# The second pass's first norm beside the first pass's output projection

**Profiler page.** How to read it: one execution, slowest core, us unless ns; L and a number is a source line. 1 busy time by engine, 2 the same in 40 slices (tenths; PEclk the granted TensorE clock), 3 DMA queues, 4 the chain that set the end, 5 groups by cost and what they waited for, 6 DMA issues and landing times.

```text
span 1405.5 us, 24852 instructions; the slowest of 8 cores (1379.4 to 1405.5 us)
## 1 busy us (share of the span) xinstructions
PE 1050.9 (75%) x7800; PEld 586.5 (42%) x7800; DVE 634.1 (45%) x1414; ACT 617.5 (44%) x988; POOL 532.6 (38%) x449
## 2 busy tenths in 40 slices
PE   0189896699982278698888999998219867868784
PEld 0144343444441233244555664443115445445552
DVE  0155536622286276742223323227616445535554
ACT  2246656632242344447888993224213323333240
POOL 2036322443395398802023124329432213313223
PEclk9999897689996599899999999999559989988998
DMA  9987959977999999999999756789979978879644
GB/s 228 152 112 126 191 127 154 130 151 87 119 171 169 181 202 131 132 123 116 111 112 109 103 90 169 104 120 162 224 243 305 281 167 228 243 199 244 124 88 78
DMA packets 122139, 221.60 MB, mean 158 GB/s; under 512 B 12588, under 2 KB 72012, under 8 KB 121432
## 3 DMA queue, kind: packets, MB, share of 16 engines
q0 software_dynamic: 92480, 127.02, 66.7%
q1 hardware_dynamic: 18408, 48.21, 11.2%
q10 hardware_dynamic: 11056, 44.04, 9.9%
HBM read 273.03 MB, written 89.06 MB: 258 GB/s over the span
## 4 chain that ended last, share of the span: by engine, by line
PE 50%; DMA 13%; issue 12%; DVE 9%; POOL 8%; ACT 5%; POOLq 1%; DVEq 1%; another core or an unknown queue 0%; ACTq 0%; SPq 0%
PE psall L130 28%; PE psall L1351 8%; PE psall L128 6%; DMA y<-screp,effi 5%; POOL ACC L153 4%; PE psall L1377 4%; PE psall L133 4%; DMA ring<-w_ada 3%; DMA X<-x 3%; ACT PL L150 2%; DVE PL L153 1%; POOL PL L153 1%; DVE PL L163 1%; POOL X L153 1%; DVE ACC L153 1%
## 5 line engine op out<-in xcount | busy, mean ns | idle before, releaser
L150 ACT ACTIVATE PL<-psall 128x1024 bf16<-128x1024 f32 x224 | 211.5, 1058 | 22.0 <-PE psall L130 21.5
L130 PE MATMUL psall<-ring,hT 128*128 128x512 bf16 x768 | 181.6, 387 | 0.0
L128 PE MATMUL psall<-X,PL 128*128 128x129 bf16 x1792 | 151.7, 229 | 20.9 <-DVE ACC L163 9.5
L130 PE MATMUL psall<-hT,ring 128*128 128x512 bf16 x640 | 150.0, 389 | 0.8 <-ACT ACC L173 0.8
L1388 POOL DMA_INDIRECT y<-PL,effi x32 | 47.5, 1485 | 257.1 <-DVE PL L1383 148.8
L128 PEld LDWEIGHTS psall<-X,PL 128*128 128x128 bf16 x1792 | 108.8, 101 | 75.6 <-issue 73.3
L153 DVE TENSOR_TENSOR PL<-psall,PL 128x512 f32<-128x512 f32 x64 | 44.0, 691 | 142.5 <-PE psall L130 135.7
L130 PEld LDWEIGHTS psall<-ring,hT 128*128 128x128 bf16 x768 | 73.9, 99 | 80.1 <-issue 5.1
L130 PE MATMUL psall<-ACC,KR 64*128 64x256 bf16 x896 | 93.4, 285 | 12.5 <-ACT PL L150 8.3
L150 ACT ACTIVATE PL<-psall,cpkb 128x512 bf16<-128x512 f32 x64 | 43.5, 687 | 132.4 <-PE psall L130 132.4
L130 PEld LDWEIGHTS psall<-hT,ring 128*128 128x128 bf16 x640 | 63.7, 100 | 79.2 <-issue 8.3
(11 more groups left out here) (198 smaller groups left out, 1973.9 us busy)
## 6 DMA issues: line engine op xcount, KB each, us to landing
X<-x SPq DMA_DIRECT2D x32, 512.0 KB, 15.8
ring<-w_in POOLq DMA_DIRECT2D x14, 1024.0 KB, 37.9
ewb<-ew_gate POOLq DMA_DIRECT2D x14, 1024.0 KB, 34.5
ewb<-ew_up POOLq DMA_DIRECT2D x14, 1024.0 KB, 32.2
ewb<-ew_down POOLq DMA_DIRECT2D x28, 512.0 KB, 28.1
ring<-w_ada POOLq DMA_DIRECT2D x12, 1024.0 KB, 37.3
ACC<-ewb ACTq DMA_DIRECT2D x5, 2048.0 KB, 22.0
X<-ewb ACTq DMA_DIRECT2D x3, 3072.0 KB, 22.2
```

The lines of the kernel that those rows point to most:

```text
L128: return self.add('pe', lambda e: e.matmul(out, lhsT, rhs, start=start, stop=stop, skip_group_check=True), [lhsT, rhs], [out])
L130: return self.add('pe', lambda e: e.matmul(out, lhsT, rhs, start=start, stop=stop), [lhsT, rhs], [out])
L150: return self.add('act', lambda e: e.activation(out, in_, func, **kw), ins, outs)
```

**Starting point.**

- time, median of 3: 1408.43 us (1401.08 to 1410.16)
- profiled execution: 1407.04 us; span 1405.5 us on the slowest core (core 4), 1379.4 to 1405.5 us over the cores
- busy share of the span: TensorE 75%, VectorE (DVE) 45%, ScalarE (ACT) 44%, GpSimd (POOL) 38%
- chain that ended last: PE 50%, DMA 13%, issue 12%, DVE 9%, POOL 8%, ACT 5%

**Task.**

```python
def _layer(x, mod, lp, lambda_init, rope, ctx_k, ctx_v):
    h = _modulate(_rmsnorm(x, lp['norm1_g']), shift1, scale1)
    z = h @ lp['w_in']                       # q | k | v | pooling channels | gate logits
    q, k = _rmsnorm(q), _rmsnorm(k)          # per 64-wide head half; rotary on the latent pass only
    o = _diff_attention(q, k_all, v_all, lam)
    attn_out = _rmsnorm(o, lp['subln_g']) * (1.0 - lambda_init) @ lp['w_br_attn']
    pool_out = _pool_mixer(p, ...) @ lp['w_br_pool']
    merged = g[..., 0, :] * attn_out + g[..., 1, :] * pool_out
    x = x + gate1[:, None, :] * (merged @ lp['w_out'])
    h2 = _modulate(_rmsnorm(x, lp['norm2_g']), shift2, scale2)
    return x + gate2[:, None, :] * _hier_moe(h2, lp), k, v     # top 1 of 4 groups, top 2 of its 4 experts
```

**Patch.** The identity is the first load of its queue, ahead of the first weights. `norm_T` is split into `norm_pre` (squares, scale, transposes) and `norm_ev` (evictions), and `norm_pre(0)` of pass 0 stands ahead of the first modulation matmuls. In pass 0, `out_norm2` loads each tile of the next input two steps after the same tile's matmuls, norms it three steps later (N1) and transposes and evicts it one step after that (N2); it returns after 8 steps, and its remaining steps, with both halves of the router, run inside the first 12 steps of the projection of pass 1. The logits' transposes go to xn and not to hT. The rotary tables are made in the first steps of that `out_norm2`, in mixT; the cached keys go to PL, and are loaded from step 9 of the projection. Every third rotary add moves from GpSimd to DVE. Two of the four conversions inside `out_norm2` of pass 0 go to the projection of pass 1. The zero fills are reordered so that fill q serves the experts with e % 4 == q; the loads of those with e % 4 == 0 wait for fill 0 alone, the others for fills 1 to 3. The bf16 weights of the third expert are loaded after the second expert's rows were asked for, not in the last steps of pass 1.

```diff
+    S.dma('pool', ident[:], ident_d[:, :], 'ident')
     W = WRing(S, ring, units)
...
-    cload(ident[:], ident_d[:, :], 'ident', q='pool')
...
+    def norm_pre(blk):
+        banks = [4 * blk + i for i in range(4)]
+        for t in range(4):
+            tile = blk * 4 + t
+            if t == 0:
+                for t2 in range(4):
+                    S.act(KR[:, 8320 + (t2 % 2) * 1024:8320 + (t2 % 2 + 1) * 1024], x1[:, tile + t2, :], AF.Square,
+                          accum_out=ss[:, tile + t2:tile + t2 + 1])
+                rms_stat(tile, 4)
+            sl = tile % 2
+            S.ts('dve', xn[sl][:], x1[:, tile, :], rstd[:, tile:tile + 1], None, ALU.mult, None)
+            for c in range(8):
+                bv = PSb[banks[c // 2]].rearrange("p (c t) -> p c t", c=2)
+                S.tr(bv[:, c % 2, t * 128:(t + 1) * 128], xn[sl][:, c * 128:(c + 1) * 128], ident[:])
+
+    def norm_ev(blk, aT, shT):
+        for c in range(8):
+            bv = PSb[4 * blk + c // 2].rearrange("p (c t) -> p c t", c=2)
+            dst = hT[:, c, blk * 512:(blk + 1) * 512]
+            if c % 2 == 0:
+                S.act(dst, bv[:, c % 2, :], AF.Identity, bias=shT[:, c:c + 1], scale=aT[:, c:c + 1])
+            else:
+                S.ts('dve', dst, bv[:, c % 2, :], aT[:, c:c + 1], shT[:, c:c + 1], ALU.mult, ALU.add)
+
+    norm_pre(0)
...
-        rankp = PS[7][:, 0:64]
+        rankp = PS[6][:, 256:320]
...
+            if p == 0:
+                yield
...
-            S.tt('dve', zc, cnt[:].rearrange("p (q k) -> p q k", q=4), bc(dtab[:, 89:93], [128, 4, 4]), ALU.mult)
+            S.tt('dve', zc, cnt[:].rearrange("p (k q) -> p q k", k=4), bc(dtab[:, 89:93], [128, 4, 4]), ALU.mult)
...
-                    in_=zt, in_offset=None)), [zidx[:, q:q + 1], zt], (), (), [('h2z', q)], dma='zf')
+                    in_=zt, in_offset=None)), [zidx[:, q:q + 1], zt], (), (), [('h2z', q)], dma='zf' if q == 0 else 'zg')
...
+    mixq = mixT[:].rearrange("p g t -> p (g t)").bitcast(F32)
+    ropet = [[mixq[:, ti * 1024 + k * 512: ti * 1024 + (k + 1) * 512].rearrange("p (t d) -> p t d", t=8) for k in range(2)]
+             for ti in range(2)]
+
+    def rope_table(ti):
+        Cg, Sg = ropet[ti]
+        gb_ = (gq_b, gk_b)[ti]
+        S.tt('pool', Cg, cosb, gb_.rearrange("p (o d) -> p o d", o=1).to_broadcast([128, 8, 64]), ALU.mult)
+        g4 = gb_.rearrange("p (a s d) -> p a s d", a=2, s=2)
+        for sidx in range(2):
+            for a_ in range(2):
+                c0 = a_ * 32 + sidx * 16
+                S.tt('pool', Sg[:, :, c0:c0 + 16], sinb[:, :, c0:c0 + 16],
+                     g4[:, a_, 1 - sidx, :].rearrange("p (o d) -> p o d", o=1).to_broadcast([128, 8, 16]), ALU.mult)
...
+            if p == 0 and s_ < 2:
+                rope_table(s_)
             if p == 0 and s_ in C_AT:
                 conv(*convs.pop(0), after=())
...
-            S.act(KR[:, 8320 + (t % 2) * 1024:8320 + (t % 2 + 1) * 1024], xs, AF.Square, accum_out=ss[:, t:t + 1])
...
             bv = PSb[4 + t % 2].rearrange("p (k s) -> p k s", k=8)
             for c in range(8):
                 S.tr(bv[:, c, :], hb8[:, t, c * 128:(c + 1) * 128], ident[:])
-            S.cp('act', hT[:, :, t * 128:(t + 1) * 128], bv)
+            S.cp('act', xn[t % 2][:].rearrange("p (k s) -> p k s", k=8), bv)
 
         def RT(t):
             for kc in range(8):
-                S.mm(lgp[:, t, 0:20], hT[:, kc, t * 128:(t + 1) * 128], rw[:, kc, :], kc == 0, kc == 7)
-
-        for s_ in range(11):
+                S.mm(lgp[:, t, 0:20], xn[t % 2][:, kc * 128:(kc + 1) * 128], rw[:, kc, :], kc == 0, kc == 7)
...
+        xnb = [KR[:, 9344 + i * 1024:10368 + i * 1024] for i in range(2)]
+
+        def N1(t):
+            S.act(KR[:, 8320:9344], x1[:, t, :], AF.Square, accum_out=ss[:, t:t + 1])
+            rms_stat(t, 1)
+            S.ts('dve', xnb[t % 2], x1[:, t, :], rstd[:, t:t + 1], None, ALU.mult, None)
+
+        def N2(t):
+            bv = PSb[7].rearrange("p (c t) -> p c t", c=8)
+            for c in range(8):
+                S.tr(bv[:, c, :], xnb[t % 2][:, c * 128:(c + 1) * 128], ident[:])
+            for c in range(8):
+                dst = hT[:, c, t * 128:(t + 1) * 128]
+                if c % 2 == 0:
+                    S.act(dst, bv[:, c, :], AF.Identity, bias=modT2[:, c, 1:2], scale=a1T2[:, c, 1:2])
+                else:
+                    S.ts('dve', dst, bv[:, c, :], a1T2[:, c, 1:2], modT2[:, c, 1:2], ALU.mult, ALU.add)
...
+        def step(s_):
             if 0 <= s_ - 2 < 8:
                 HB(s_ - 2)
+            if p == 0 and 0 <= s_ - 5 < 8:
+                N1(s_ - 5)
             if s_ < 8:
                 MM(s_)
...
             if 0 <= s_ - 2 < 8:
                 TR(s_ - 2)
+            if p == 0 and 0 <= s_ - 6 < 8:
+                N2(s_ - 6)
             if s_ < 8:
                 PM(s_)
+            if p == 0 and 0 <= s_ - 2 < 8:
+                t = s_ - 2
+                S.dma('sp', x1[:, t, :], x[1024 + t * 128: 1152 + t * 128, :], ('xl', t))
             mid(s_)
-            if p == 1 and s_ == 8:
-                L_bf(2)
             if 0 <= s_ - 3 < 8:
                 RT(s_ - 3)
             if s_ == 6:
-                r0 = router(p, 0)
-            if 6 <= s_ <= 9:
-                next(r0)
-            if s_ == 9:
-                for _ in r0:
+                rt[0] = router(p, 0)
+            if 6 <= s_ <= (9 if p == 1 else 13):
+                next(rt[0], None)
+            if s_ == 9 and p == 1:
+                for _ in rt[0]:
                     pass
+            if p == 0:
+                if s_ == 11:
+                    rt[1] = router(p, 1)
+                if 11 <= s_ <= 19:
+                    next(rt[1], None)
+
+        for s_ in range(8 if p == 0 else 11):
+            step(s_)
+        if p == 0:
+            return step
         if p == 1:
             S.dma('sp', g1b[:], g2row[1:2, :].to_broadcast([128, 1024]), 'g1b', kin=[('g2row', 1, 0), ('g2row', 1, 512)])
         for _ in router(p, 1):
             pass
...
-    def run_pass(p):
+    def run_pass(p, tail=None):
         nseq, L = (4, 256) if p == 0 else (1, 1024)
-        if p == 1:
-            xload(1)
+        if p == 0:
+            for blk in range(2):
+                if blk == 1:
+                    norm_pre(blk)
+                norm_ev(blk, a1T2[:, :, p], modT2[:, 0:8, p])
+            late_consts()
+
+        ckb = PLb[:, 0:4096].rearrange("p (j c) -> p j c", j=4)
+
+        def cache_load():
             S.dma('sp', g1b[:], g1row[0:1, :].to_broadcast([128, 1024]), 'g1b', kin=[('g1row', 0), ('g1row', 512)])
-        norm_T(a1T2[:, :, p], modT2[:, 0:8, p])
-        if p == 0:
-            late_consts()
-        else:
             for jt in range(4):
-                S.dma('pool', mixT[:, jt, :], ck[jt * 128:(jt + 1) * 128, :], ('ckl', jt))
+                S.dma('pool', ckb[:, jt, :], ck[jt * 128:(jt + 1) * 128, :], ('ckl', jt))
                 S.dma('pool', vtok[:, 8 + jt, :, 0:128],
                       cv[jt * 128:(jt + 1) * 128, :].rearrange("p (h e) -> p h e", h=8), ('vtc', jt))
...
-                S.tt('pool', t1, t1, t2, ALU.add)
+                S.tt('dve' if n % 3 == 2 else 'pool', t1, t1, t2, ALU.add)
                 S.tt('pool', g8(qkb[b2]), g8(t1), rsb, ALU.mult)
 
         def qk_E3(n):
-            if p == 1 and n % 6 == 1:
+            if p == 1 and n % 4 == 1:
...
-            bk = 6 + (n % 2)
+            bk = (4 if p == 1 and n < 10 else 6) + (n % 2)
...
         for s_ in range(NQK + 4):
             if s_ < NQK:
                 qk_M(s_)
+            if p == 1 and s_ < 12:
+                tail(s_ + 8)
+            if p == 1 and s_ == 9:
+                cache_load()
...
-                    S.tr(bv[:, h, :], mixT[:, jt, h * 128:(h + 1) * 128], ident[:])
+                    S.tr(bv[:, h, :], ckb[:, jt, h * 128:(h + 1) * 128], ident[:])
...
-        out_norm2(p, wtmp)
+        return out_norm2(p, wtmp)
...
-    C_AT = (1, 3, 5, 7)
+    C_AT = (1, 4)
...
-        h2keys += [('h2z', q) for q in range(5)]
+        h2keys.append(('h2z', 4))
+        hz = [('h2z', q) for q in range(4)]
...
                     out=HI[b][0:n, :], in_=zrow[:, :] if n == 8 else h2slot[r0:r0 + n, :])) for n in ns],
-                      (), [HI[b]], h2keys, dma=('hs', b))
...
         hs_load(srcs[1])
+        L_bf(2)
         L_bf(3)
         L_bf(4)
...
-    run_pass(0)
-    run_pass(1)
+    run_pass(1, run_pass(0))
...
-    dtab[:, 85:89] = 2080.0 * (4 * np.arange(4)[None, :] + quarter) + (part - 32 * quarter)
+    dtab[:, 85:89] = 2080.0 * (np.arange(4)[None, :] + 4 * quarter) + (part - 32 * quarter)
```

More of the change, by code:

```diff
@@ L552, in ada_gate, with rms_stat @@
         store(0, gb[:, c0:c0 + 512])
+    def rms_stat(t0, n):
+        S.act(rstd[:, t0:t0 + n], ss[:, t0:t0 + n], AF.Ln, bias=EPS, scale=1.0 / 1024.0)
+        S.act(rstd[:, t0:t0 + n], rstd[:, t0:t0 + n], AF.Exp, scale=-0.5)
+    def norm_pre(blk):
```

(25 more changed lines are left out.)

**Predicted.** The prediction took the boundary of the passes to wait on a chain, not an engine. Boundary 65 - 12 - 18 = 35 us, then 1408 - 35 - 9 - 4 = 1360 us; it predicted 1361 us, range 1340 to 1383.

**After the run.** The kernel now needs 2.2% more time.

The kernel after takes 1441.95 us (median of 4 runs, 1435.74 to 1461.90), beside 1408.85 us for the kernel before in the same comparison: a ratio of 1.0218, interval 1.0173 to 1.0263. It is slower by 2.2%, where 1361 us were forecast. The profiled execution took 1435.74 us; its span is 1434.1 us on core 4 (1414.4 to 1434.1 us over the cores). The kernel before differs by some 10 us from chip to chip (medians of 1398 to 1409 us), so the experiments are judged by their ratio to it on the same chip. In some executions of any of these kernels the cores of a whole die run slower at a lower clock (here the one of 1461.90 us); all ratios leave these out, so a ratio is not always the quotient of the medians beside it.

The account below looks back on a forecast made before the run.

Parts of the forecast that it names:

- what comes back: Boundary of the passes: the time lost again once the gap is filled, 12 us for the projection and 18 us for waits.
- the gap of 65 us: Between the passes, 425 to 490 us, TensorE works 12 of 65 us; the change was to nearly remove this gap.
- 12 us for a longer projection: Second pass's projection: DVE and GpSimd take moved work, both near 100 to 110 us, so 12 us was allowed.
- 18 us for steps that wait for loads: Boundary: eight stores and eight loads share one queue, eight loads alone took some 38 us; 18 us allowed for waiting steps.
- relief for GpSimd's later work: Projection: GpSimd gives up the rotary tables and ten adds (adds about 13 us), and takes 16 scatters (20 us).
- The start: Kernel start: the identity wait of 6.25 us and 4 us of transposes go under the weight loads, saving 9 us.
- The experts' start: At the experts, the first load waits for one zero fill instead of four, 1.27 us apart, saving 4 us.
- the later weight loads: At the experts: the expert weights loaded later should cost nothing.
- The other side: Boundary: late tiles in DVE's and ScalarE's queues stall projection and routing, full DMA delays expert weights; 1415 us, slower at 0.03.

**Why the prediction was wrong.**

**The main cause.** The second pass's norm, now done tile by tile, and the first pass's routing did not run *beside* the projection but as links of one chain: DVE and ScalarE take their instructions in order, so each small norm operation stands between a projection step and its own eviction, and GpSimd's scatters stand ahead of the projection's sums. The first 12 of the projection's 32 steps took 99.2 us instead of 32.8, which is 66.4 us lost against 31.1 us won by starting it sooner. With the old boundary put back, and only the changes at the start and at the experts kept, the kernel took 0.994 of the time before instead of 1.022. With only the early loads added to that it took 0.990: the loss lies in the rest of the new boundary, not in the loads. With the eight small evictions of each tile made two larger operations it took 1.013, and the boundary 11.1 us less.

Where the work stands matters less than how long it became: with all of it put ahead of the projection the kernel still took 1.016 (an interval that overlaps that of 1.022), and the boundary 227.4 us, against 233.9 with it interleaved and 199.6 before. One cause of the length can be read from the rows. In the kernel before, ScalarE and DVE evict a block of four tiles side by side:

```profile
474.78 2.79 ACT L150 ACTIVATE hT<-psall,modT,a1T 128x512 bf16<-128x512 bf16 x4 [4.49 <-PE psall L133]
...
475.66 2.55 DVE L159 TENSOR_SCALAR hT<-psall,a1T,modT 128x512 bf16<-128x512 bf16 x4 [1.50 <-ACT hT L150]
```

That is 3.4 us for four tiles, 7 us for the pass; by tiles, with both engines taking turns, it is 4 us for each, some 32 us of both queues for the eight. No run tried the norm by tiles, the spread routing or the moved cached keys, adds and conversions each alone, so how the remaining loss divides between them is not shown.

**The step that failed: what comes back.** The prediction let the gap of 65 us nearly go, and gave back 12 us for a longer projection and 18 us for steps that wait for loads. The step that failed is the 12 us. From the first to the last of its 32 steps the projection took 95.5 us before and 160.9 us after, 65.4 us more. Busy time over just these stretches, before and then after (length, then PE, PEld, DVE, ACT, POOL, granted clock, DMA share, GB/s):

```profile
489.77:585.27 95.50, 75.58 (x395) 34.08 (x394) 67.25 (x126) 42.56 (x119) 82.48 (x83) 0.94 1.10 159
```

```profile
450.32:611.18 160.86, 95.23 (x483) 44.32 (x484) 95.82 (x217) 59.53 (x160) 88.28 (x88) 0.76 0.82 125
```

- *12 us for the longer projection.* It was found by adding busy times: DVE and GpSimd would both come near 100 to 110 us, so little would be lost. The sums were not far off, 95.8 us for DVE and 88.3 for GpSimd; but it took 160.9 us to do them, and from 450 to 507 us no engine was busy half of the time. The cost was the length of the chain: Squares of the norm at 482.09 and 493.11 us, 11.0 us for one step, and 8.3 us (99.2 / 12) in the mean, where it had been 2.7. Grouping the evictions, or putting the norm later in the step as well, left the time where it was (1.021 and 1.024): the same links in another order. Only a shorter link helped: 2.4 us instead of 4.0 us a tile took 11.1 us off the boundary.
- *18 us for loads.* No Square of the norm waited for a load on core 4, and on three other cores one did, for 0.3 to 1.2 us. A load's median from issue to landing was 12.4 us after, 35.2 us before. This term was nearly nothing.
- *65 us of gap.* The prediction read the load at 445.43 us as the first, issued after the routing; it is the last of eight that the queue had issued from 432.26 us on, beside the routing. The Squares waited for them in five places, 16.8 us together.

```profile
432.26 13.50 SPq L183 DMA_DIRECT2D X<-x  x8
```

```profile
  DMA X<-x: 16.8, 5
```

The rest of the gap was routing and norm, work that had to be put somewhere. With early loads alone the projection began 10 to 17 us sooner after the output projection on six of the eight cores: that was about what the gap had to give.

**The rotary tables were on the path.** The prediction counted them as relief for GpSimd's later work. Made in the first two output steps, they hold up the residual sums. Timeline of the kernel after:

```profile
387.27 4.34 POOL L153 TENSOR_TENSOR mixT<-cpkb 128x512 f32<-128x512 f32 x5
...
393.00 1.29 DVE L153 TENSOR_TENSOR PL<-psall,g1b 128x512 f32<-128x512 f32 x2 [2.93 <-POOL X L153]
...
401.81 1.29 DVE L153 TENSOR_TENSOR PL<-psall,g1b 128x512 f32<-128x512 f32 x2 [3.67 <-POOL X L153]
```

DVE waits 2.93 and 3.67 us, and these two steps take 8.1 and 8.8 us, where before the same steps took 4.3 and 5.3. With the evictions made two operations and the tables six steps later, the boundary was 3.3 us shorter than with the two operations alone, 0.1 to 3.4 us over the cores (the ratio moved from 1.013 to 1.009, with overlapping intervals).

**The second half of the 12 steps** (42.6 us for steps 7 to 12, where before they took 16.3) has another face. Its first step still holds the last tile's evictions and routing on DVE; behind it GpSimd is the busiest engine, 30.5 of the 43 us from 507 to 550: scatters of 1 us, the issue of the cached keys and values, and the projection's adds behind them.

```profile
545.26 0.58 PE L133 MATMUL psall<-identb,ACC 128*128 128x128 bf16 x4 [8.05 <-POOL ACC L153]
```

TensorE waits 8.05 us for one sum of GpSimd. These six steps are 26 of the 66 us. With the norm and the routing put ahead of the projection, so that little but the last scatters and the cache loads was left beside it, its first 12 steps still took 52.8 us instead of 32.8, and TensorE waited 14.82 us for a sum behind eight scatters and 6.82 us for one behind eight issues of cached keys and values. So some 20 us is an estimate for GpSimd's queue; no run separated the scatters from the cache loads.

**The clock took its part.** From 450 to 507 us the granted clock was 0.62: some groups of eight projection matmuls took 3.6 us (450.32), at the level of 1.2 GHz, others 1.89 us (455.54), at 2.4. The slow group at 450.32 came shortly after TensorE had idled 9.89 us, the fast one at 455.54 after it had worked for 5 us with hardly a pause. In these rows the lower clock follows the waits; and as a step's chain took 11 us where its matmuls took 1.9 or 3.6, the clock is not what made the steps long.

**The start was right.** 9 us were predicted and 8.4 us measured (the output projection begins at 377.32 us, not 385.69).

```profile
19.74 1.59 PE L133 MATMUL psall<-identb,xn 128*128 128x128 bf16 x13
```

The transposes run at 20 us, under the weight loads, and the evictions follow at 55.85 us, right behind the modulation.

**The experts' start: gained and mostly given back.** 4 us were predicted, and the later weight loads were to cost nothing. Timeline after:

```profile
1059.47 0.97 POOL L704 DMA_INDIRECT h2slot<-screp,zidx  x1 [0.30 <-issue]
...
1062.38 0.33 SPq L1364 DMA_DIRECT2D hT<-h2slot  x1
...
1070.40 4.94 PE L1403 MATMUL psall<-ring 128*128 128x256 bf16 x32 [1.35 <-ACT ring L173]
...
1072.74 4.68 ACTq L183 DMA_DIRECT2D KR<-ewb  x1
...
1079.48 0.66 ACT L1406 ACTIVATE xn<-psall 128x256 bf16<-128x256 f32 x2
```

From the last zero fill to the first load of rows it is 2.9 us instead of 9.4. But ScalarE issues the moved weight loads ahead of its first activation, one of them for 4.68 us, and that activation comes 9.1 us after the first expert matmul began instead of 3.3. From the last fill to it, 20.0 us remain of 22.0.

**The other side had been named.** The prediction's strongest way to a slower kernel was that work in DVE's and ScalarE's in-order queues would stall projection and routing for as long as the gap saved, 1415 us, at a chance of 0.03. Its reason, late tiles and full DMA engines, did not occur (DMA share 0.59 and 0.75); the queues did it with the tiles in place. Much of one step's chain could have been added up from durations in the trace before; those of the small evictions stand in no row of it.

**What a reader of the page might have followed.** The Trainium skill ("Perfetto Trace Analysis", section "Optimization Strategy") says that interleaving regimes with different most-contended engines may improve performance. Here it did not: the boundary took 233.9 us with the work interleaved and 227.4 us with the same work ahead of the projection. Both regimes need DVE and ScalarE in turn, several times a step.

**What to carry to other kernels.**

Before work is moved beside a loop, write down one step of that loop as a chain through the in-order queues, with the moved instructions in their places, and add up durations along it; busy time summed per engine says only what is possible at best. A gap is worth the wait that ends it (here 16.8 of 65 us), not its length, and the part of a change that takes that wait away (the early loads, 0.990) is to be tried by itself. An operation that is cheap in blocks of 512 columns need not be cheap in pieces of 128: here four tiles took 3.4 us one way and 16 us the other.

**What the runs showed of the hardware.**

- A PSUM eviction of 128x128 bf16 costs far more than a quarter of one of 128x512: with the evictions grouped by engine, four in a row took 2.09 us on ScalarE (0.52 each) and 1.70 us on DVE (0.43 each), where four of 128x512 in the kernel before took 2.79 us (0.70) and 2.55 us (0.64).
- DVE's addition of two operands in SBUF (128x1024 bf16) took 1.23 us alone and up to 5.44 us while GpSimd ran tensor operations. Timeline of the kernel with two operations and late tables:

```profile
430.77 2.35 POOL L153 TENSOR_TENSOR PL<-X,xst 128x1024 f32<-128x1024 f32 x1
430.80 5.44 DVE L153 TENSOR_TENSOR hT<-hT,modT 128x1024 bf16<-128x1024 bf16 x1
...
433.08 3.88 POOL L153 TENSOR_TENSOR mixT<-cpkb 128x512 f32<-128x512 f32 x5
```

  The Trainium skill ("GPSIMD Engine Reference", section "Specifications") says that GpSimd shares its SBUF interface with VectorE, which contends in instructions with two SBUF inputs; these rows agree.
- Issuing a weight load held ScalarE's queue for 4.68 us with others ahead of it; the same issue took 0.40 us in the kernel before.
